# Sample-token attention on one core: one projection unit set ahead of the first turns, the other units one step earlier

## The chip, the cores and the metric

The kernel runs on one core of a Trainium2 chip. The core has TensorE (PE; its weight loads are shown apart as PEld), VectorE (DVE), ScalarE (ACT), GpSimd (POOL) and SyncE (SP), which here only issues DMAs. The metric is the device time of one execution in microseconds (us). Every time below is in us unless ns is written.

## The reference, cut to what matters

One decoder layer runs over a prompt of 1024 tokens and over 8 sample sequences of 8 new tokens (64 sample tokens). The part that matters here is the attention of the sample tokens against their cached windows, in three head groups, and the projection of the same normed tokens for a later stage:

```
proj = h @ w_in                     # q, k, v, HGRN2 f, i, q, out-gate, branch gates
for gi, (window, dil) in enumerate(ATT_GROUPS):         # (128,1), (512,4), (2048,16)
    kall = concatenate([kbuf, k]); vall = concatenate([vbuf, v])
    kg, vg = take(kall, idx), take(vall, idx)            # taps t, t-d, t-2d, ...
    s = einsum('bthd,btjhd->bthj', q, kg) * Dh**-0.5 + bias
    o = einsum('bthj,btjhd->bthd', softmax(s), vg)
```

Window 2048 holds only 1024 past rows, so the caches are 128, 512 and 1024 rows for each sequence. After that come the merge of the groups, the recurrence (which reads the projections q and out-gate), the output, and a mixture of single-neuron experts, which takes most of the time.

## The kernel before

The program is a list of stages, with a barrier of all engines between two stages (`pr.clear_semaphores`). The stage of this case is `attention_sample`; it lies between `project_attend` and `attention_merge`.

The stage does two things at once. The first is the attention. It runs in six groups n = 0 to 5: i (sequences 0 to 3, then 4 to 7) by g (the head group), n = i*3 + g. A group has four turns, one for each sequence b, numbered q = n*4 + b, 24 in all. In a turn PE transposes the sequence's keys into `ps_k` (L1091; 2 transposes for g = 0, 8 for g = 1 and 2), ACT copies them to `k_t` (L1146), and PE multiplies them with the queries into `ps_s` (L1101) and `ps_on` (L1104). After the four turns DVE adds the bias and takes the maximum (L1195 to L1203), ACT takes the exponential (L1152), PE transposes the probabilities (L1109) and multiplies them with the values (L1116), and DVE and POOL put the record out. This is one chain, group by group.

The second is filler for PE: the projection of 1024 columns (`C_ZQ` on) in 8 chunks c of 128 columns. A chunk is three units, numbered c*3 + u: 512 tokens, 512 tokens and 64 tokens, 24 in all. I call a unit of 512 tokens large and one of 64 tokens small, so units 2, 5, 8 and so on are small. A unit is 24 matmuls in `fill(q)` (L1073), in f16 with the weights split in a high and a low part: ACT makes the high part (`high(c)`, L1125), DVE the low part (`low(c)`, L1160), SP loads the weights (`load_weights(c)`, L1021) into two buffers, ACT empties a finished unit (`empty`, L1133), and SP stores a chunk (`store(c)`, L1025). Unit q stands in turn q, between the key transposes and the wait for the copy.

At the start of the stage SP loads the queries, keys and values of the new tokens (`new`, three DMAs, L1016) and then the weights of chunks 0 and 1. PE waits for the three loads and turns them in three rounds of four transposes (L1061), each handed to DVE for a copy to `new_tt` (L1170). Only then does PE run `pe.sem_inc(pv_done, 3)` (L1077), and SP waits for `pv_done` (L1036) before it issues the cache loads of group 0, and of groups 1 and 2 behind them. The caches of groups 3, 4 and 5 wait in the same way for the end of groups 0, 1 and 2. SP's program is one queue: weights of chunk n, store of chunk n - 3, wait, caches of group n; after group 5 it goes on with store(3), weights 6, store(4), weights 7.

ACT's program in turn q is: copy of the keys, `empty(q - 1)`, and in every third turn (q % 3 == 1) `high(q // 3 + 1)`; after the fourth turn it waits for the maximum and runs the exponential. `high(c)` waits for the weights of chunk c in SBUF; `empty` of a chunk's first unit waits until the chunk two before it is stored.

Of the kernel before, what the change touches and what calls it, by code (L numbers as in the profile page):

```python
# [21 lines left out]
P = 128  # L22
D = 1024
KD = D // P
SEQ = 1024
NB, NT = 8, 8
NS = NB * NT
TOK = SEQ + NS
# [4 lines left out]
GW = HPG * DH  # L33
# [939 lines left out]
def attention_sample(pr, h_hi, h_lo, w_v):  # L973
# [15 lines left out]
    with ExitStack() as cx:  # L989
# [22 lines left out]

        @block.sync
        def _(sp):
            for g in range(3):
                sp.dma_start(new[0:NS, :, g, :], t["proj_n"][SEQ:TOK, g * 3 * GW:(g + 1) * 3 * GW]  # L1016
                             .rearrange("s (j c) -> s j c", j=3)).then_inc(loaded, 16)
            def load_weights(c):
                if c >= 2:
                    sp.wait_ge(w_lo_done, c - 1)  # L1020
                sp.dma_start(zw[c % 2][:, :, :], w_v[:, :, C_ZQ + c * P:C_ZQ + (c + 1) * P]).then_inc(w_in[c % 2], 16)  # L1021

            def store(c):
                sp.wait_ge(emptied, (c + 1) * UNITS + 2)
                sp.dma_start(t["proj_t"][c * P:(c + 1) * P, :], z[c % 2][:, :]).then_inc(z_stored[c % 2], 16)  # L1025

            for c in range(2):
                load_weights(c)
            for i in range(2):
                for g in range(3):  # L1030
                    n = i * 3 + g
                    if n >= 2:
                        load_weights(n)
                    if n >= 3:
                        store(n - 3)
                    sp.wait_ge(pv_done, i * 3 + g + 1)  # L1036
                    for buf, name in ((kc, "k"), (vc, "v")):
                        src = t[f"cache_{name}{g}"][0].rearrange("b w h d -> b w (h d)")[bass.ds(i * 4, 4)]
                        if g == 0:
                            sp.dma_start(buf[g][:, :, :], src.rearrange("b p c -> p b c")).then_inc(kv_in[g], 16)  # L1040
                        elif g == 1:
                            sp.dma_start(buf[g][:, :, :], src.rearrange("b (p k) c -> p b (k c)", p=P)).then_inc(kv_in[g], 16)
                        else:
                            v = src.rearrange("b (u r) c -> u b (r c)", r=16)
                            for e in range(2):
                                sp.dma_start(buf[g][64 * e:64 * e + 64, :, :],
                                             v[:, :, e * 4 * GW:(e + 1) * 4 * GW]).then_inc(kv_in[g], 16)
            for c in range(6, CHUNKS):
                store(c - 3)
                load_weights(c)  # L1050
            for c in range(CHUNKS - 3, CHUNKS):
                store(c)
            for s in range(2):
                sp.wait_ge(z_stored[s], CHUNKS // 2 * 16)

        @block.tensor
        def _(pe):
            pe.wait_ge(loaded, 48)
            for g in range(3):
                for j in range(4):  # L1060
                    mm = nc.tensor.transpose(ps_k[:, 0, j * NS:(j + 1) * NS],  # L1061
                                             new[0:NS, j // 2, g, (j % 2) * P:(j % 2 + 1) * P], pr.c("ident")[0:NS, 0:NS])
                mm.then_inc(new_tr, 1)
                pe.wait_ge(new_t, g + 1)
            def fill(q):
                c, u, s = q // UNITS, q % UNITS, q // UNITS % 2
                a, e = u * 512, min(u * 512 + 512, TOK)
# [6 lines left out]
                                              start=(k == 0 and j == 0), stop=(k == KD - 1 and j == 2))  # L1074
                mm.then_inc(filled, 1)

            pe.sem_inc(pv_done, 3)  # L1077
            pe.sem_inc(scored, 2)
            for i in range(2):
                for g in range(3):  # L1080
# [4 lines left out]
                    for b in range(4):  # L1085
# [5 lines left out]
                                mm = nc.tensor.transpose(ps_k[:, hp, kb * P:(kb + 1) * P], kc[g][:, b, a:a + P],  # L1091
                                                         pr.c("ident"))
                        mm.then_inc(ktr, 1)
                        fill(q)
                        if b == 0:
                            pe.wait_ge(picked, n + 1)
                        pe.wait_ge(kt_done, q + 2)
# [22 lines left out]
        def _(act):  # L1120
# [18 lines left out]
            for i in range(2):  # L1139
                for g in range(3):  # L1140
                    n, w = i * 3 + g, NKB[g] * P
                    for b in range(4):
# [1 line left out]
                        act.wait_ge(ktr, q + 1)  # L1144
                        act.wait_ge(scored, q + 1)
                        nc.scalar.copy(k_t[b % 2][:, :, 0:w], ps_k[:, :, 0:w]).then_inc(kt_done, 1)  # L1146
                        if q:
                            empty(q - 1)
                        if q % UNITS == 1 and 2 <= q // UNITS + 1 < CHUNKS:
                            high(q // UNITS + 1)  # L1150
                    act.wait_ge(m_ready, n + 1)
                    nc.scalar.activation(prob[:, 0:w + NS], sc[:, 0:w + NS], ACT.Exp, bias=nb[:, :], scale=0.125,  # L1152
                                         accum_out=den[:, :]).then_inc(exp_done, 1)
            empty(CHUNKS * UNITS - 1)

        @block.vector
        def _(dve):
# [7 lines left out]
            for g in range(3):  # L1165
                nc.vector.memset(qbd[g][:, :, :, :, :], 0.0).then_inc(zeroed, 1)
            dve.wait_ge(zeroed, 5)
            for g in range(3):
                dve.wait_ge(new_tr, g + 1)
                nc.vector.tensor_copy(new_tt[:, :, g, :, :],  # L1170
# [2 lines left out]
            dve.sem_inc(t_done, 1)  # L1173
            dve.sem_inc(pt_ready, 1)
            dve.sem_inc(picked, 1)
            for c in range(2):
                low(c)
            for i in range(2):
                for g in range(3):
                    n, nk, w = i * 3 + g, NKB[g], NKB[g] * P  # L1180
# [4 lines left out]
                        cp = nc.vector.tensor_copy(qbd[g][e:e + 64, hp, :, h, :], new_tt[  # L1185
                            e:e + 64, 0, g, hp, bass.ds(i * 32, 32)].rearrange("p (b t) -> p b t", b=4))
                    cp.then_inc(qbd_done, 1)
                    if n in (1, 3, 4):
                        low({1: 2, 3: 5, 4: 6}[n])
                    dve.wait_ge(scored, n * 4 + 6)  # L1190
                    slope = pr.c("slope_s")[:, g:g + 1]
                    a = AT[f"pens0{g}"][0]
# [8 lines left out]
                    nc.vector.tensor_reduce(m8[:, :], sc[:, 0:w + NS], AX, ALU.max).then_inc(mstep, 1)  # L1201
                    dve.wait_ge(mstep, n * 2 + 2)
                    nc.vector.tensor_scalar(nb[:, :], m8[:, :], -0.125, None, ALU.mult).then_inc(m_ready, 1)  # L1203
                    if n in (1, 2, 4):
                        low({1: 3, 2: 4, 4: 7}[n])
                    dve.wait_ge(p_turned, n + 1)
                    nc.vector.tensor_copy(p_t[:, 0:nk + 1, :], ps_pt[:, 0:nk + 1, :]).then_inc(pt_ready, 1)

# [1561 lines left out]
```

## Time and profile before

| what | value |
|---|---|
| median of 3 runs | 4803.94 (4803.65 to 4811.72) |
| the profiled execution's own time | 4805.57 |
| its span, first to last instruction | 4803.8 |
| PE busy | 4403.3 (92%) |
| DVE, ACT, POOL busy | 2371.1, 1165.5, 998.9 |
| mean granted TensorE clock | 0.957 |

The span is what the trace covers; 1.8 lie around it. Busy shares are averages over all stages. The rows further down come from five views. A timeline row gives start, duration, engine, line, operation, output<-inputs, how many, and in brackets the idle time of the engine before it and what ended it; a matmul's duration overlaps the next one's start. A windows row gives for a stretch the busy time of each engine, the granted TensorE clock (1.00 is 2.4 GHz, 0.50 is 1.2 GHz), the DMA engines' share and GB/s. A lines row gives busy us and mean ns of a kind of instruction. A DMA row gives KB and the time from the start of the issue to the landing.

### The profile page before, as it was taken

Reading aid. Unit: us, or ns where it says so; the run is one execution under the profiler, and the core shown is the slowest. Engines: PE = TensorE matmul, PEld = TensorE weight load, DVE = VectorE, ACT = ScalarE, POOL = GpSimd, SP = SyncE. Lnnn points to the kernel's source line nnn. Section 1 sums busy time; section 2 is a strip of 40 time slices with the busy share of each in tenths; the row PEclk is TensorE's granted clock in tenths of the full one; section 3 lists DMA queues with packets and bytes.
Section 4 is the critical chain, followed back from the end, with each engine's and each line's share of the span. In section 5 each row is a group of like instructions: output and inputs, shape, how many; then the busy total and the mean of one; then the engine's idle time right before and its main releaser. Section 6 shows DMA issues by size and latency. Waiting matters only on the chain. (4 is left out here: it accounts for less than half of the span.)

```text
span 4803.8 us, 66976 instructions
## 1 busy us (share of the span) xinstructions
PE 4403.3 (92%) x26658; PEld 2287.5 (48%) x26658; DVE 2371.1 (49%) x4421; ACT 1165.5 (24%) x1691; POOL 998.9 (21%) x543
## 2 busy tenths in 40 slices
PE   4999686898678989999999989999999999999993
PEld 3675341566335445555555544444444444444441
DVE  4132112775453048999999255555555332332334
ACT  4233110342442023334434211011011111111113
POOL 0000000331020000000000065555555223223220
PEclk8999798997898999999999999999999999999996
DMA  5232625331632158899876787677676444444422
GB/s 180 87 111 70 180 74 190 120 100 56 232 105 88 53 149 234 259 280 283 242 214 205 197 163 150 142 148 147 144 148 131 94 102 91 96 101 90 101 60 85
DMA packets 1028830, 684.61 MB, mean 143 GB/s; under 512 B 847010, under 2 KB 926970, under 8 KB 1020347
## 3 DMA queue, kind: packets, MB, share of 16 engines
q1 hardware_dynamic: 1017860, 591.63, 48.6%
q10 hardware_dynamic: 4896, 71.31, 3.5%
q0 software_dynamic: 5824, 18.10, 1.0%
q8 instruction: 187, 3.06, 0.3%
q14 instruction: 63, 0.52, 0.0%
HBM read 438.53 MB, written 205.97 MB: 134 GB/s over the span
## 5 line engine op out<-in xcount | busy, mean ns | idle before, releaser
L2577 PE MATMUL ex_psy<-ex_vhi,ex_wboth 128*128 128x512 f16 x4352 | 1321.8, 379 | 12.4 <-issue 12.4
L2537 PE MATMUL ex_psa<-h_hi,ex_uth 128*128 128x512 f16 (+1 forms) x3072 | 878.2, 317 | 21.6 <-DMA ex_utl<-ex_ulo 20.1
L2537 PE MATMUL ex_psa<-h_lo,ex_uth 128*128 128x512 f16 (+1 forms) x3072 | 879.6, 317 | 0.0
L2577 PE MATMUL ex_psy<-ex_vlo,ex_wboth 128*128 128x512 f16 x2304 | 873.9, 379 | 0.0
L2263 POOL TENSOR_SCALAR ex_v<-ex_v 128x1024 f32<-128x1024 f32 x128 | 409.1, 3196 | 2201.6 <-DMA ex_v<-in_peer_v_dram 2201.6
L2537 PE MATMUL ex_psa<-h_hi,ex_utl 128*128 128x512 f16 (+1 forms) x3072 | 866.2, 317 | 0.0
L2577 PEld LDWEIGHTS ex_psy<-ex_vhi,ex_wboth 128*128 128x128 f16 x4352 | 426.1, 98 | 521.7 <-issue 14.1
L2518 DVE TENSOR_TENSOR ex_acc<-ex_acc,ex_psy 128x512 f32<-128x512 f32 x558 | 376.9, 684 | 513.5 <-PE ex_psy L2577 513.1
L2289 ACT ACTIVATE ex_wa<-ex_psa 128x512 f32<-128x512 f32 (+1 forms) x384 | 178.5, 472 | 1063.1 <-PE ex_psa L2537 968.5
L2537 PEld LDWEIGHTS ex_psa<-h_hi,ex_uth 128*128 128x128 f16 x3072 | 292.3, 98 | 262.4 <-DMA ex_utl<-ex_ulo 20.6
L2507 DVE SCALAR_TENSOR_TENSOR ex_wa<-ex_wa,ex_gate 128x1088 f32<-128x1088 f32 x128 | 194.1, 1516 | 442.7 <-ACT ex_wa L2289 421.8
L2537 PEld LDWEIGHTS ex_psa<-h_hi,ex_utl 128*128 128x128 f16 x3072 | 291.3, 98 | 242.1 <-issue 0.8
L2537 PEld LDWEIGHTS ex_psa<-h_lo,ex_uth 128*128 128x128 f16 x3072 | 291.0, 98 | 238.9 <-issue 0.6
L2348 ACT ACTIVATE ex_wboth<-ex_wa 128x1088 f16<-128x1088 f32 x128 | 142.1, 1110 | 886.9 <-DVE ex_wa L2507 867.9
L2577 PEld LDWEIGHTS ex_psy<-ex_vlo,ex_wboth 128*128 128x128 f16 x2304 | 225.5, 98 | 266.8 <-issue 0.6
L2271 POOL TENSOR_TENSOR ex_vlo<-ex_v,ex_vhi 128x1024 f16<-128x1024 f32 x128 | 291.7, 2279 | 10.9
L2509 DVE TENSOR_TENSOR ex_wboth<-ex_wa,ex_wboth 128x1024 f16<-128x1024 f32 x128 | 171.7, 1342 | 152.7 <-ACT ex_wboth L2348 152.7
L2369 DVE SCALAR_TENSOR_TENSOR ex_ulo<-ex_u,ex_uhi 128x1024 f16<-128x1024 f32 x128 | 158.1, 1235 | 158.4 <-ACT ex_uhi L2283 157.3
L2299 ACT ACTIVATE rt_stage<-rt_psg 128x1024 f32<-128x1024 f32 x136 | 139.2, 1023 | 326.0 <-PE rt_psg L2561 326.0
L582 PE MATMUL pa_ps_f<-pa_whi,h_hi 128*128 128x384 f16 (+3 forms) x576 | 196.5, 341 | 22.0 <-DVE pa_wlo L725 22.0
L582 PE MATMUL pa_ps_f<-pa_wlo,h_hi 128*128 128x384 f16 (+3 forms) x576 | 196.0, 340 | 0.0
L582 PE MATMUL pa_ps_f<-pa_whi,h_lo 128*128 128x384 f16 (+3 forms) x576 | 196.0, 340 | 0.0
(358 smaller groups left out, 5634.6 us busy)
## 6 DMA issues: line engine op xcount, KB each, us to landing
gate_all<-rt_stage ACTq DMA_DIRECT2D x34, 2048.0 KB, 7.9
ex_gate<-gate_all SPq DMA_DIRECT2D x128, 544.0 KB
ex_u<-in_peer_u_dram SPq DMA_DIRECT2D x128, 512.0 KB, 4.9
ex_v<-in_peer_v_dram SPq DMA_DIRECT2D x128, 512.0 KB, 7.9
act_all<-ex_wa SPq DMA_DIRECT2D x80, 544.0 KB, 3.5
ex_wa<-act_all SPq DMA_DIRECT2D x80, 544.0 KB, 3.8
ad_w<-in_ada_w_dram SPq DMA_DIRECT2D x8, 2048.0 KB, 10.0
pa_w<-in_w_in_dram SPq DMA_DIRECT2D x10, 1024.0 KB, 7.7
```

Of the source, the lines that this page charges most:

```text
L582: mm = nc.tensor.matmul(ps_f[u % 2][0:rows, 0:cw], h[:, k, m * P:m * P + rows], x[s][:, k, 0:cw], start=(k == 0 and e == 0), stop=(k == KD ...
L2263: nc.gpsimd.tensor_scalar(v[s][:, :], v[s][:, :], SPLIT, None, ALU.mult).then_inc(v_sc, 1)
L2271: nc.gpsimd.tensor_tensor(v_lo[k][:, :], v[s][:, :], v_hi[k][:, :], ALU.subtract).then_inc(v_lo_done, 1)
L2289: nc.scalar.activation(wa[s][:, a:e], ps_a[:, bank_of(c, s):bank_of(c, s) + e - a], ACT.Gelu_apprx_tanh, scale=1.0 / SPLIT).then_inc(gelu_ ...
L2299: nc.scalar.activation(stage[m % 2][:, :, q * BT:(q + 1) * BT], ps_g[:, :, :].rearrange("p t e -> p e t"), ACT.Copy, scale=1.0 / GSCALE).t ...
L2348: nc.scalar.activation(w_both[k][:, 0:TOK], wa[s][:, :], ACT.Copy).then_inc(w_hi_done, 1)
L2369: V.scalar_tensor_tensor(u_lo[s][:, :, :].rearrange("p k d -> p (k d)"), u[s][:, :], SPLIT, u_hi[s][:, :, :].rearrange("p k d -> p (k d)") ...
L2507: V.scalar_tensor_tensor(wa[s][:, :], wa[s][:, :], WSCALE, gate[s][:, :], ALU.mult, ALU.mult).then_inc(w_done, 1)
L2509: V.tensor_tensor(w_both[k][:, TOK + NS:], wa[s][:, 0:SEQ], w_both[k][:, 0:SEQ], ALU.subtract)
L2518: V.tensor_tensor(part, part, ps_y[n % YB][:, :], ALU.add).then_inc(added, 1)
L2537: mm = nc.tensor.matmul(ps_a[:, at:at + e - a], x[s][:, k, :], h[:, k, a:e], start=(k == 0 and j == 0), stop=(k == KD - 1 and j == 2))
L2577: mm = nc.tensor.matmul(ps_y[n % YB][:, :], w, v_[:, a * 512:(a + 1) * 512], start=(j == 0), stop=(j == len(mms) - 1))
```

## The change

Unit 0 of the projection is run ahead of PE's three rounds over the new tokens, and turn q now runs unit q + 1; turn 23 has none. SP issues the weights of chunk 0 first, then the three loads of the new tokens, then the weights of chunk 1. DVE makes `low(0)` ahead of its three copies and `low(1)` behind them. ACT empties unit q in turn q, and `high(2)` to `high(7)` stand in turns 3, 6, 9, 12, 15 and 18 instead of 4, 7, 10, 13, 16 and 19. On DVE `low(4)` moves from behind the maximum of group 2 to that group's start.

```diff
         def _(sp):
-            for g in range(3):
-                sp.dma_start(new[0:NS, :, g, :], t["proj_n"][SEQ:TOK, g * 3 * GW:(g + 1) * 3 * GW]
-                             .rearrange("s (j c) -> s j c", j=3)).then_inc(loaded, 16)
             def load_weights(c):
...
+            load_weights(0)
+            for g in range(3):
+                sp.dma_start(new[0:NS, :, g, :], t["proj_n"][SEQ:TOK, g * 3 * GW:(g + 1) * 3 * GW]
+                             .rearrange("s (j c) -> s j c", j=3)).then_inc(loaded, 16)
+            load_weights(1)
+
...
-            for c in range(2):
-                load_weights(c)
...
         def _(pe):
-            pe.wait_ge(loaded, 48)
-            for g in range(3):
-                for j in range(4):
-                    mm = nc.tensor.transpose(ps_k[:, 0, j * NS:(j + 1) * NS],
-                                             new[0:NS, j // 2, g, (j % 2) * P:(j % 2 + 1) * P], pr.c("ident")[0:NS, 0:NS])
-                mm.then_inc(new_tr, 1)
-                pe.wait_ge(new_t, g + 1)
             def fill(q):
...
+            fill(0)
+            pe.wait_ge(loaded, 48)
+            for g in range(3):
+                for j in range(4):
+                    mm = nc.tensor.transpose(ps_k[:, 0, j * NS:(j + 1) * NS],
+                                             new[0:NS, j // 2, g, (j % 2) * P:(j % 2 + 1) * P], pr.c("ident")[0:NS, 0:NS])
+                mm.then_inc(new_tr, 1)
+                pe.wait_ge(new_t, g + 1)
             pe.sem_inc(pv_done, 3)
             pe.sem_inc(scored, 2)
...
                         mm.then_inc(ktr, 1)
-                        fill(q)
+                        if q + 1 < CHUNKS * UNITS:
+                            fill(q + 1)
...
                         nc.scalar.copy(k_t[b % 2][:, :, 0:w], ps_k[:, :, 0:w]).then_inc(kt_done, 1)
-                        if q:
-                            empty(q - 1)
-                        if q % UNITS == 1 and 2 <= q // UNITS + 1 < CHUNKS:
+                        empty(q)
+                        if q % UNITS == 0 and 2 <= q // UNITS + 1 < CHUNKS:
                             high(q // UNITS + 1)
...
-            empty(CHUNKS * UNITS - 1)
...
             dve.wait_ge(zeroed, 5)
+            low(0)
...
-            for c in range(2):
-                low(c)
+            low(1)
...
-                    if n in (1, 3, 4):
-                        low({1: 2, 3: 5, 4: 6}[n])
+                    if 1 <= n <= 4:
+                        low((2, 4, 5, 6)[n - 1])
...
-                    if n in (1, 2, 4):
-                        low({1: 3, 2: 4, 4: 7}[n])
+                    if n in (1, 4):
+                        low({1: 3, 4: 7}[n])
```

## Rows read from the trace of the kernel before

**Rows 1.** Windows view, the whole stage.
```profile
498.80:750.90 252.10, 201.61 (x1140) 101.83 (x1140) 38.64 (x94) 40.49 (x68) 3.25 (x6) 0.87 0.40 113
```

**Rows 2.** Timeline of PE, start of the stage.
```profile
504.37 0.69 PE L1061 MATMUL as_ps_k<-const,as_new 64*128 64x64 f32 x4 [18.37 <-DMA as_new<-proj_n]
513.65 0.69 PE L1091 MATMUL as_ps_k<-const,as_k 128*128 128x128 f32 x2 [6.10 <-DMA as_v<-in_cache_v_dram]
```

**Rows 3.** Timeline of SP, start of the stage.
```profile
498.87 1.95 SPq L1016 DMA_DIRECT2D as_new<-proj_n  x3
508.13 0.37 SPq L1040 DMA_DIRECT2D as_k<-in_cache_k_dram  x1
510.19 0.77 SPq L1021 DMA_DIRECT2D as_zw<-in_w_in_dram  x1
```

**Rows 4.** DMA view: weights issued at 549.93, at 500.86, and at 510.19.
```profile
as_zw<-in_w_in_dram SPq DMA_DIRECT2D x1, 512.0 KB, 4.9
...
as_zw<-in_w_in_dram SPq DMA_DIRECT2D x1, 512.0 KB, 5.1
...
as_zw<-in_w_in_dram SPq DMA_DIRECT2D x1, 512.0 KB, 15.9
```

**Rows 5.** Timeline of PE, group 1: first products of turns 4, 5 and 6.
```profile
553.22 1.90 PE L1101 MATMUL as_ps_s<-as_kt,as_qbd 128*32 128x512 f32 x4
...
557.48 1.90 PE L1101 MATMUL as_ps_s<-as_kt,as_qbd 128*32 128x512 f32 x4 [0.40 <-ACT as_kt L1146]
...
565.74 1.90 PE L1101 MATMUL as_ps_s<-as_kt,as_qbd 128*32 128x512 f32 x4
```

**Rows 6.** Windows view of line 1073 alone (PE, PEld, clock, DMA): unit 1.
```profile
522.90:528.20 5.30, 5.20 (x24) 2.35 (x24) 1.00 1.10 255
```

**Rows 7.** Timeline of SP and ACT, groups 3 and 4.
```profile
633.19 0.43 SPq L1021 DMA_DIRECT2D as_zw<-in_w_in_dram  x1
...
655.50 0.45 ACT L1152 ACTIVATE as_prob<-as_sc,as_nb 128x192 f32<-128x192 f32 x1 [6.68 <-DVE as_nb L1203]
...
663.66 1.06 ACT L1125 ACTIVATE as_zwhi<-as_zw 128x1024 f16<-128x1024 f32 x1
```

**Rows 8.** Lines view by shape, whole stage: the weights' low parts.
```profile
L1160 DVE SCALAR_TENSOR_TENSOR as_zwlo<-as_zw,as_zwhi 128x1024 f16<-128x1024 f32 x8 | 9.7, 1221 | 19.9 <-ACT as_zwhi L1125 19.5 <-DVE as_newt L1170 0.3
```

**Rows 9.** Windows view: before turn 0; turn 0; turns 1 to 3; turns of group 3.
```profile
508.00:510.00 2.00, 0.00 (x0) 0.00 (x0) 1.66 (x3) 0.75 (x1) 0.00 (x0) 0.50 0.15 26
...
513.60:521.95 8.35, 8.30 (x27) 3.35 (x27) 0.00 (x0) 0.37 (x1) 0.00 (x0) 0.66 1.03 412
521.95:536.45 14.50, 14.50 (x104) 8.11 (x103) 0.00 (x0) 2.24 (x6) 0.00 (x0) 1.00 1.05 240
...
631.70:653.40 21.70, 21.70 (x128) 11.00 (x129) 1.23 (x1) 3.68 (x9) 0.31 (x1) 0.92 1.02 226
```

**Rows 10.** Windows view: first transpose to last product of groups 1, 2, 4, 5.
```profile
544.20:574.00 29.80, 29.39 (x153) 14.52 (x153) 1.23 (x1) 7.56 (x10) 0.41 (x1) 0.90 0.37 113
590.79:614.84 24.05, 23.65 (x152) 12.99 (x152) 0.00 (x0) 6.17 (x9) 0.34 (x1) 0.93 0.57 216
...
660.29:690.06 29.77, 29.37 (x152) 14.55 (x152) 1.23 (x1) 7.56 (x10) 0.34 (x1) 0.90 0.05 20
706.85:730.89 24.04, 23.64 (x152) 12.99 (x152) 0.00 (x0) 5.22 (x8) 0.32 (x1) 0.93 0.07 25
```

**Rows 11.** Timeline of ACT and PE in turn 23.
```profile
729.83 1.01 ACT L1146 COPY as_kt<-as_ps_k 128x1024 f32<-128x1024 f32 x1 [6.75 <-PE as_ps_k L1091]
...
730.89 1.90 PE L1101 MATMUL as_ps_s<-as_kt,as_qbd 128*32 128x512 f32 x4 [0.40 <-ACT as_kt L1146]
```

**Rows 12.** DMA view: weights issued at 633.19, then weights issued at 649.23.
```profile
as_zw<-in_w_in_dram SPq DMA_DIRECT2D x1, 512.0 KB, 22.6
...
as_zw<-in_w_in_dram SPq DMA_DIRECT2D x1, 512.0 KB, 10.3
```

**Rows 13.** Windows view, DMA rate in group 3.
```profile
652.00:654.00 2.00, 2.00 (x14) 1.09 (x13) 0.00 (x0) 0.00 (x0) 0.00 (x0) 1.00 1.07 359
```

## The prediction

> **What bounds the kernel now.** I read the page first: PE is busy 92% of the span, but that is an average, and the change touches one stage only. The windows view gives that stage [rows 1]: 252.10 from its first DMA issue to the first of the next stage, PE busy 201.61 of it at a mean granted clock of 0.87. So about 50 of the stage are PE idle time. Nothing behind the stage overlaps it (there is a barrier), so whatever the stage gains or loses the kernel gains or loses.
>
> The timelines then show what the stage consists of. It is one chain: loads of the new tokens, three rounds on PE and DVE, cache loads, six groups of four turns with a tail each. At the start PE does nothing until the new tokens have landed (504.37, idle 18.37) [rows 2]; its three rounds end in `pv_done`, on which SP issues the first cache load at 508.13 [rows 3], and PE waits again until the keys and values of group 0 have landed, 513.65, idle 6.10 [rows 2]. This is the part to look at: two waits of PE in the first 15 us, of which the second begins only when PE itself has finished the rounds. From 508.13 to 513.65, 5.52, PE has no work while the projection's weights of chunk 0 have been in SBUF since 500.86 + 5.1 = 505.96 [rows 4].
>
> In the turns themselves PE is the bound, with one exception. Three starts of first products in group 1 give the length of a turn by its unit [rows 5]: turn 5, small unit, lasts 557.48 - 553.22 = 4.26 and ends in an idle 0.40 on ACT's copy of the keys; turn 6, large unit, 565.74 - 557.48 = 8.26 and no idle. The matmuls of a large unit take 5.20 at the full clock [rows 6], but a turn with one is only 4.00 longer than one with a small unit, since the small one lies partly under the wait for the copy.
>
> **The change part by part.** All times are of the profiled execution: span 4803.8, own time 4805.57, median of the runs 4803.94. I work out a difference and set it on the median; on its own time the execution would come out at 1.6 more.
>
> (1) *The weights of chunk 0 first on the queue.* They are issued at 498.87 instead of 500.86. Landing takes 4.9 where only other loads' ends are on the queue and 5.1 behind the three loads of the new tokens [rows 4]. I take 4.9, since nothing is ahead of it: 503.8. The two ends are so near that I widen them to 4.4 to 5.3. The new tokens' loads come one issue later (some 0.65, 1.95 / 3 [rows 3]) and now have 512 KB ahead of them; they landed by 504.37 [rows 2] and may land 2.5 later. PE needs them only after unit 0, which ends near 514, so this costs nothing; without that cover it would be those 2.5.
>
> (2) *High and low part of chunk 0.* ACT needs 1.06 [rows 7], DVE 1.22 [rows 8]: 503.8 + 1.06 + 1.22 and some 0.05 for the two handovers is 506.1. DVE's memsets are done by then, and the three copies that `low(0)` now stands ahead of wait for PE anyway.
>
> (3) *Unit 0 ahead of the rounds.* PE starts it at 506.1 instead of standing idle. The granted clock is 0.50 at that point [rows 9]. Turn 0 shows what a large unit costs from such a start: 8.35 for two transposes, the unit and the handover, at a mean clock of 0.66 [rows 9], so about 8.0 for the unit. The turns of group 3 hold three large units and a small one like group 0's and start at the slow clock too; they take 21.70, group 0's 8.35 + 14.50 = 22.85 [rows 9]. So such a start can be 1.1 cheaper when the clock rises earlier. I take 8.0 (a range of 6.9 to 8.5): unit 0 ends at 514.1. The unit's other instructions go with it: `empty(0)` on ACT stays in turn 0.
>
> The three rounds took 508.13 - 504.37 = 3.76 up to the cache load's issue [rows 2, 3]. They are mostly handovers and DVE copies; at the full clock, which unit 0 has brought about, I take 3.3 (between 2.8 and 3.8). The cache load is then issued at 514.1 + 3.3 = 517.4, against 508.13: 9.3 later. This is the heart of the case. Unit 0 does fill an idle PE, but `pv_done` now stands behind unit 0 in PE's program, so all cache loads of the stage's start are queued behind it: SP waits at L1036 with the caches of groups 0, 1 and 2 and the weights of chunk 2 behind it, and PE waits for the first of these. The second idle, 5.52, is not filled; it stands unshortened behind the unit. Front: **+9.3** (7.5 to 10.5).
>
> On this part a rule of the Trainium skill bears. The rows show the clock at 0.50 before turn 0 [rows 9], after PE had waited, and the first large unit paying for it. The Trainium skill, "TensorE: Matmul & The Clock Gate", section "HAM oscillation — how this bites in real kernels", says that bursts of matmuls parted by waits for DMA start at the slow clock each time, and advises against cutting work up like this. By this rule the change adds one cold burst: unit 0 costs 8.0 and not 5.2, and unit 1 in turn 0 is cold again. Without the rule (all but one burst at the full clock) the front would be +6.5, and the sum 2.8 less.
>
> (4) *The turns.* The number of units in turns falls by one large one (unit 0), and each other moves up. Group 0 had large, large, small, large and gets large, small, large, large; group 3 likewise keeps three large and one small. The others: group 1 goes from three large (first one large) to two, first one small; group 2 the other way; group 4 from three to two; group 5 from small, large, large, small to large, large, small, none. The windows of the groups as they are [rows 10] give 29.80 for a group that begins with a large unit and has three, 24.05 for one that begins with a small one and has two. So group 1 -5.75, group 2 +5.75, group 4 -5.75. Group 5 is not shown as such. Turn 23 without a unit: the transposes release the copy at 729.83, it takes 1.01, and the products start at 730.89 [rows 11]; the small unit lies wholly under this copy, so none costs the same as small: 0. Its sequence large, large, small, none is then 29.80 - 4.00 = 25.80, against 24.04: +1.76. Sum of the turns: -5.75 + 5.75 - 5.75 + 1.76 = **-3.99**, which is one large turn turned into one of the short ones. The phase at which the clock rises can move each of these by up to 1.1, so -6 to -2.
>
> (5) *`high` one turn earlier.* In turns 3, 6, 9, 12, 15 and 18 ACT now waits for weights before it goes on. Five have room. Chunk 2 lands 15.9 after its issue at 510.19 [rows 3, 4], 526.1, which is 12.4 after turn 0's start; turn 3 begins at least 22.85 - 8.35 = 14.5 after it [rows 9]. Chunks 3, 4, 5 and 7 have more room than this by the timeline. Chunk 6 has none. It is issued at 633.19 behind four cache loads of 1 MB, and lands 22.6 later at 655.79 [rows 7, 12]. ACT was done with turn 15 at 655.50 - 6.68 = 648.82 and idle until the exponential of group 3 at 655.50 [rows 7]. Before, `high(6)` ran at 663.66. Now it stands ahead of that exponential: ACT waits until 655.79, takes 1.06, and the exponential starts at 656.88, 1.38 late. The issue of these loads and the turns of group 3 both hang on the end of group 2, so the relation stays. Queued behind this wait are only the exponential, PE's transposes of the probabilities and so the group's tail. **+1.4** (0 to 2.5). `empty(15)`, ahead of it, waits for store(3), which the queue holds just ahead of these weights, so it is not what ends last.
>
> (6) *The rest.* `low(4)` earlier on DVE stands where DVE waits for the turns of its group anyway; the last `empty` leaves the end of the stage, where it lay beside the tail; both 0. Turn 23's shorter work leaves PE idle 0.7 more ahead of group 5's tail; if the clock fell earlier for it, some 1.
>
> Sum: +9.3 - 4.0 + 1.4 = **+6.7**. Predicted: 4803.94 + 6.7 = 4810.6.
>
> **The rivals.** *A, clearly slower.* The weights of chunk 6 land later than now, because store(4) and the weights of chunk 7 (544 and 512 KB) are issued some 6 us sooner: `empty(14)` and `low(5)` come a turn earlier, while the cache loads still hold the queue. If the DMA engines serve them beside chunk 6, then at 359 GB/s [rows 13] 1.08 MB push it back by up to 3.0. It decides from the point where chunk 6 lands after 655.50 - 1.06 = 654.4; each us beyond delays group 3's tail by one. The price is 3.0 on top, and with a front at its upper end of 10.5 the time is 6.7 + 3.0 + 1.2 = +10.9, 4814.8. For it speaks that the engines' share is 1.07 there [rows 13]; against it that chunk 6 and 7 land in the order of their issue, 655.79 and 649.23 + 10.3 = 659.5 [rows 7, 12].
>
> On this the Trainium skill, "DMA: Bandwidth & Descriptors", section "Queues, rings and completion order", says that the engines take descriptors in ring order but that completion is not first in, first out for an issuing engine. By its first half chunk 6 keeps its landing and the sum stands; by its second a landing can slip past the later ones, as in rival A.
>
> *B, the clock helps.* The clock rises early in unit 0 (6.9 instead of 8.0), and the units at the groups' starts fall better: front +8.2, turns -5.5, exponential +1.4 gives +4.1; if unit 0 also left the clock up until turn 0, 2.8 less again: +1.3, 4805.2. Against the latter: some 5.5 of idle PE before turn 0, and 0.50 after the same wait now.
>
> *C, faster.* The cache loads are not on the path of the start, or land faster than 5.5 because the queue is quieter, and unit 0 is free. Then only the turns count: -4.0 + 1.4 = -2.6, 4801.3. For it: the weights of chunk 1 are long done when the caches come. Against it: PE's first key transposes wait for this DMA alone [rows 2], and SP's issue hangs on `pv_done` in the code. This would still be within 0.2%.
>
> *D, the change doesn't do what it says.* Unit 0 would start late, since its weights or their low part hold it (a landing of 5.1 or more, or DVE still at its memsets). Each us is one more for the cache loads. It is in the range of the front.
>
> **How the numbers follow.** Forecast 4810.6, chance 0.60; A 0.17; B 0.16; C 0.03; D 0.04, at about 4812. 0.2% of 4804 is 9.6, about what a measurement of this kernel can tell from no change; the three runs of before alone lie 8 apart. The forecast's own terms end to end give +1.5 to +11. For 8 in 10 I leave out C and what lies beyond A: 4803.5 to 4816. Slower by over 9.6 takes A and the top of the forecast and of D: 0.17 + 0.05 + 0.01 = 0.23. Faster by over 9.6: nothing above reaches it, 0.02. Same: 0.75.
>
> **What would show it.** In the changed trace: SP's first cache load some 18.5 behind the stage's first issue instead of 9.3; PE busy from about 7 behind it, with 24 matmuls, 12 or so at the slow clock; an unchanged idle of some 5.5 before the first key transposes; groups 1 and 4 near 24 and group 2 near 29.8 from first transpose to last product, group 5 near 25.8; `high(6)` ahead of group 3's exponential with ACT waiting for a DMA, and that exponential 1.4 later behind its maximum. The prediction is wrong if the cache loads are issued at 508 as before, if the idle before turn 0 shrinks, or if a large turn's saving is 5.2 and not 4.0.

## The result and the profile after

The changed kernel's median is 4816.09 (4811.65 to 4821.1) against 4806.72 (4802.24 to 4815.15) for the kernel before in the same rounds, 20 runs of each: ratio 1.0019, interval 1.0013 to 1.0026, so +9.4 (+6.2 to +12.5). It is slower, by just less than the 0.2% (9.6) up to which I had called a result "same". The forecast was +6.7 as a difference; the 4810.6 stood on a median of three runs of before. The profiled execution took 4816.16, its span is 4814.5.

I read the windows view first, as before: the stage from its first DMA issue to the next stage's first, then group 1 from first transpose to last product.

```profile
498.40:757.77 259.37, 202.90 (x1140) 101.35 (x1140) 38.81 (x94) 40.61 (x68) 3.25 (x6) 0.86 0.39 110
551.14:576.23 25.09, 24.69 (x153) 13.25 (x153) 1.15 (x1) 6.17 (x9) 0.40 (x1) 0.89 0.46 137
```

The stage takes 259.37 against 252.10 [rows 1], 252.05 if both ends are read from the issues: +7.3. PE does the same 1140 matmuls and is busy 1.3 longer; the other 6 are idle time. Where it went, with the stage cut at PE's first key transposes of each group (the front runs from the stage's first issue to those of group 0):

| | front | group 0 | 1 | 2 | 3 | 4 | 5 to the stage's end | stage |
|---|---|---|---|---|---|---|---|---|
| before | 14.78 | 30.56 | 46.58 | 40.91 | 28.59 | 46.56 | 44.07 | 252.05 |
| after | 22.41 | 30.33 | 42.68 | 46.69 | 31.60 | 41.19 | 44.47 | 259.37 |
| difference | +7.63 | -0.23 | -3.90 | +5.78 | +3.01 | -5.37 | +0.40 | +7.32 |

The front, in the timeline of SP:

```profile
498.40 0.38 SPq L1018 DMA_DIRECT2D as_zw<-in_w_in_dram  x1
...
515.41 0.37 SPq L1041 DMA_DIRECT2D as_k<-in_cache_k_dram  x1
```

of ACT:

```profile
503.01 1.06 ACT L1128 ACTIVATE as_zwhi<-as_zw 128x1024 f16<-128x1024 f32 x1 [14.20 <-DMA as_zw<-in_w_in_dram]
```

and of PE:

```profile
505.46 0.61 PE L1067 MATMUL as_ps_z<-h_hi,as_zwhi 128*128 128x512 f16 x1 [20.12 <-DVE as_zwlo L1161]
...
508.84 0.41 PE L1067 MATMUL as_ps_z<-h_hi,as_zwlo 128*128 128x512 f16 x1
...
512.42 0.46 PE L1075 MATMUL as_ps_k<-const,as_new 64*128 64x64 f32 x4
...
520.81 0.69 PE L1093 MATMUL as_ps_k<-const,as_k 128*128 128x128 f32 x2 [5.98 <-DMA as_v<-in_cache_v_dram]
```

The first cache load is issued 17.01 behind the stage's first issue, against 9.26 before [rows 3], and PE is then idle 5.98 for it, as it was idle 6.10 before [rows 2]. The unit sits ahead of the gate and the wait behind the gate is as long as ever. The row at 508.84 is the first matmul at the full clock: the clock rose 3.4 into the unit, after eight slow matmuls.

The end of group 3, in the timeline of ACT:

```profile
655.46 0.37 ACT L1149 COPY as_kt<-as_ps_k 128x256 f32<-128x256 f32 x1 [5.83 <-PE as_ps_k L1093]
663.68 0.60 ACT L1136 ACTIVATE as_z<-as_ps_z 128x512 f32<-128x512 f32 x1 [7.85 <-DMA proj_t<-as_z]
665.25 1.06 ACT L1128 ACTIVATE as_zwhi<-as_zw 128x1024 f16<-128x1024 f32 x1 [0.98 <-DMA as_zw<-in_w_in_dram]
666.22 0.44 ACT L1154 ACTIVATE as_prob<-as_sc,as_nb 128x192 f32<-128x192 f32 x1
```

and of PE:

```profile
660.53 0.62 PE L1104 MATMUL as_ps_s<-as_kt,as_qbd 128*32 128x128 f32 x4
...
666.80 0.69 PE L1112 MATMUL as_ps_pt<-const,as_prob 128*128 128x128 f32 x2 [5.43 <-ACT as_prob L1154]
668.01 1.10 PE L1119 MATMUL as_ps_on<-as_v,as_pt 128*32 128x256 f32 x8 [0.52 <-DVE as_pt L1208]
```

The exponential starts 5.69 behind the last turn's products; before it was 655.50 - 653.40 = 2.10 [rows 7, 9]. ACT stood first on `empty(15)` for store(3), then on `high(6)` for the weights.

Of the timed +9.4, the stage accounts for 7.3, which lies inside the interval of the timing. Where the other 2 lie stays open. From the first load of the later stage `mo_mix` to the end the thirteen traces differ by several us (3505.6 to 3511.7), in no order that follows the edits. Over the twelve changed kernels of this study, among them four whose stage is shorter than before's, the difference of the timed medians lies above the stage's difference each time, by 0.3 to 3.9 and by 1.6 on average. The stage of the one trace of before is not shown to be off by that: from turn 0 to the stage's end it takes 237.27, and the two kernels that leave the turns as they were (experiments 9 and 10) take 237.42 and 236.92.

### The profile page after: what moved, and what is told of

Its sections match the earlier page's. It is cut to its first block and busy times, and to the rows that moved or that the text cites. A ratio compares the mean times of both kernels' runs of the same rounds, so it can differ in the third digit from the quotient of the medians.

```text
span 4814.5 us, 66976 instructions
## 1 busy us (share of the span) xinstructions
PE 4408.0 (92%) x26658; PEld 2287.8 (48%) x26658; DVE 2370.7 (49%) x4421; ACT 1164.7 (24%) x1691; POOL 997.0 (21%) x543
```

## Experiments

The theory: the front costs what it does since `pv_done`, the gate of the cache loads, stands behind unit 0 in PE's program; the turns give back one large turn (some 4); group 3's exponential pays for loads that are not there. Rivals: that the front is due to the new order of the queue or of DVE's work; that the loss in group 3 is the clock's or the turns' and not the wait's; that turns gain less and something else is late. "Front" below is always the time from the stage's first issue to the first key transposes.

**1. The gate ahead of the unit.**

```diff
+            pe.sem_inc(pv_done, 3)
             fill(0)
             pe.wait_ge(loaded, 48)
...
-            pe.sem_inc(pv_done, 3)
             pe.sem_inc(scored, 2)
```

> The changed kernel with one edit: PE runs `pe.sem_inc(pv_done, 3)` first, ahead of unit 0, so SP may issue the first cache loads right behind the weights of chunk 1. In the changed kernel turn 0's transposes start 22.4 us behind the stage's first issue (520.81 - 498.40), in the kernel before 14.8. Theory G (the order of `pv_done` behind unit 0 holds the cache loads): the first cache load is issued about 3 us behind the first issue instead of 17.0, has landed before the rounds end, and turn 0 starts when the rounds end, about 17.1 behind, 5.3 sooner; PE has then not idled, so the first turn takes 6.3 and not 8.1. Stage 259.4 - 5.3 - 1.7 = 252.4, kernel within 1 us of the kernel before. Theory C (the front's cost is the cold clock of an additional burst): turn 0 keeps its start within 1 us, and at most 2 us go. Theory Q (the queue: the caches take their bandwidth whenever they are issued, and now they delay the weights and new tokens): turn 0 starts no sooner than 20 behind, since the new tokens or chunk 1 land later.

Measured: front 18.97 (-3.44 against the change), stage 255.43 (+3.4 against before), time 4811.2, ratio 1.001 (1.0001 to 1.0019). The timeline of PE at turn 0:

```profile
517.14 0.66 PE L1093 MATMUL as_ps_k<-const,as_k 128*128 128x128 f32 x2 [2.78 <-DVE as_qbd L1186]
```

The wait for the caches no longer ends last, so the gate was its cause. But PE is now idle 2.78 for DVE, which makes `low(1)` and group 0's query copies behind the rounds. That work had been hidden under the 5.98. Experiment 8 takes it up. So theory G held for the gate and missed the size. The front is 1.9 longer than expected, for that idle, and the stage 3.0, since turn 0 then began at the slow clock and took 8.62 (517.14 to the next key transposes at 525.76), not 6.3.

**2. The unit behind the gate and the rounds.** `fill(0)` moved to behind the two `sem_inc`.

> The changed kernel with unit 0 behind the three rounds and behind `pv_done`, so it runs while PE waits for the first caches. Theory G: the rounds end about 10 us behind the first issue (0.5 later than before, the new tokens being second on the queue), the caches are issued then, unit 0 runs from there for 7 to 8.3 us, and turn 0 starts when it ends, 17.5 to 18.5 behind, 4 to 5 sooner than in the changed kernel, with the clock up (first turn 6.3). Stage 253 to 254, kernel +1 to +2 on the kernel before. Theory C: turn 0 starts where it does in the changed kernel or the gain is only the 1.7 of the warm first turn.

Measured: front 19.92, group 0 26.90 (3.4 shorter than the change's), stage 252.71 (+0.7), time 4807.72, ratio 0.9999 (0.999 to 1.0008). The timeline of PE:

```profile
506.83 0.69 PE L1074 MATMUL as_ps_k<-const,as_new 64*128 64x64 f32 x4 [21.31 <-DMA as_new<-proj_n]
...
518.69 0.38 PE L1093 MATMUL as_ps_k<-const,as_k 128*128 128x128 f32 x2
```

No idle at turn 0: the unit fills the wait for the caches, runs on some 2.7 past their landing (issue at 510.50, and 5.5 as before, against 518.69), and hands group 0 a clock that is up. Against that, the rounds start 8.06 behind the stage's first issue instead of 5.5, since the new tokens' loads are behind the weights. This is the "without that cover it would be those 2.5" of step 1. The front came out 1.4 later than the top of what was expected, the gain over the change being 2.5 and not 4 to 5: the first cache load went out at 11.73 and not at 10, and the unit took 7.9 (510.83 to 518.69). The stage is 6.7 shorter than the change's with only the place of one unit different: 2.5 in the front, 3.4 in group 0, and 0.7 net in the later groups, whose work is the same. That settles what the unit ahead of the gate costs.

**3. `high(6)` back behind group 3's exponential.**

```diff
+                        if q == 15:
+                            continue
                         empty(q)
...
+                    if n == 3:
+                        empty(15)
+                        high(6)
```

> The changed kernel with ACT's `empty(15)` and `high(6)` moved from turn 15 to behind the exponential of group 3. In the changed kernel that exponential starts 3.6 us behind its maximum (666.22 against 662.6) because ACT waits for the store of chunk 3 (663.68) and the weights of chunk 6 (665.25). Theory H (this wait is on the chain): the exponential starts 0.05 behind its maximum, group 3 from its first transpose to that of group 4 falls from 31.6 to 28.0, and the stage from 259.4 to 255.8; kernel 3.6 less than the changed one. Theory N (the tail of group 3 is held by something else, say PE's clock or the picked record): group 3 stays above 31, the kernel stays at that of the changed one.

Measured: group 3 26.92 (-4.68), group 4 42.54 (+1.35), stage 256.83 (-2.5), time 4813.26, ratio 1.0017 (1.0008 to 1.0026). In ACT's timeline the exponential now waits for the maximum alone:

```profile
664.37 0.45 ACT L1156 ACTIVATE as_prob<-as_sc,as_nb 128x192 f32<-128x192 f32 x1 [6.80 <-DVE as_nb L1209]
```

The loss in group 3 is the wait's. It is 4.7 there and not 3.6, the rest being the slow clock after PE's idle 5.43. Group 4 gives 1.35 back: in the changed kernel its first products took 2.33 (below), here 2.97, as the clock rose later in it; the part behind its last products is 0.7 longer too (17.55 against 16.85).

```profile
672.32 2.97 PE L1104 MATMUL as_ps_s<-as_kt,as_qbd 128*32 128x512 f32 x4
```

**4. Store 3 and the weights of chunk 6 ahead of group 5's caches.**

```diff
+                    if n == 5:
+                        store(3)
+                        load_weights(6)
                     sp.wait_ge(pv_done, i * 3 + g + 1)
...
-            for c in range(6, CHUNKS):
+            for c in range(7, CHUNKS):
```

> The changed kernel with SP's store(3) and weights of chunk 6 moved ahead of the wait for group 2's end and of the cache loads of group 5. ACT's program is as in the changed kernel. Theory H: both have landed long before turn 15, so `high(6)` runs in turn 15 without a wait for a DMA and group 3 takes 28.0 instead of 31.6; the stage 255.8, kernel 3.6 less than the changed one, as with the late `high`. If instead ACT is held by the instructions' place and not by the queue, group 3 stays at 31.6. The caches of group 5 land as before.

Measured: group 3 26.91, group 4 42.47, stage 255.58 (-3.8), time 4814.22, ratio 1.0013 (1.0004 to 1.0022). ACT's timeline:

```profile
656.02 1.06 ACT L1131 ACTIVATE as_zwhi<-as_zw 128x1024 f16<-128x1024 f32 x1
...
662.44 0.45 ACT L1157 ACTIVATE as_prob<-as_sc,as_nb 128x192 f32<-128x192 f32 x1 [5.36 <-DVE as_nb L1207]
```

The weights are there in turn 15 and nothing waits. This run also weighs the turns by themselves: from turn 0 to the stage's end it takes 233.18, before 237.27, so the turns give **-4.09**, and the wait in the changed kernel costs 236.96 - 233.18 = **+3.78**. The time moved less than the stage (-1.9 against -3.8), within the width of the two intervals, so the sizes here are the traces', not the timing's.

**5. The old order of the queue.** In the changed kernel the three loads of the new tokens stand ahead of both weights again.

> The changed kernel with SP's old order: the three loads of the new tokens first, then the weights of chunks 0 and 1. Theory G (unit 0 is what PE does first and everything behind it moves with it): the weights of chunk 0 land about 7.1 us behind the first issue instead of 4.6, unit 0 starts at 9.5 instead of 7.1, the first cache load is issued at 19.5 instead of 17.0 and turn 0 starts at 24.9 instead of 22.4. Stage 259.4 + 2.5 = 261.9, kernel 2.5 more than the changed one. Theory Q (the queue order is of no account, since the new tokens then come sooner): turn 0 within 0.5 of 22.4.

Measured: front 25.39 (+2.98), stage 262.59 (+3.2), time 4819.83, ratio 1.0032 (1.0019 to 1.0044); turn 0 still begins with an idle of 6.01 for the caches' values. So the new queue order is a gain of 3 where unit 0 is ahead of the rounds. The rival that blamed it for the front falls.

**6. Unit behind the gate, old queue**, and **7. the same with chunk 6's weights early** (the edits of 2 and 5, then of 2, 4 and 5).

> The units one step earlier, but unit 0 behind the rounds and `pv_done`, and SP's old order. With the new order the same placing had the new tokens landed 8.1 us behind the first issue, the first cache load at 11.7 and turn 0 at 19.9. Theory G: the rounds start at 5.5 and the first cache load is issued at 9.3, as in the kernel before; unit 0 takes the 5.5 of the wait and 2 to 2.8 more, so turn 0 starts at 17.0 to 17.6 with the clock up. Stage 252.7 - 2.5 = 250.2, against 252.05 before; kernel 1 to 2 less than the kernel before. Theory Q: turn 0 stays at 19.9 or the stage at 252.7.

> The kernel labelled z1_behind_old_queue with store(3) and the weights of chunk 6 ahead of group 5's cache loads. Theory H: ACT has no wait for a DMA in turn 15, the exponential of group 3 follows its maximum at once, and the stage is 3.8 less than that of z1, 246.4, as it was between the changed kernel and the same edit on it. Against the kernel before: 252.05 - 246.4 = 5.7 less in the stage, kernel about 4801, ratio 0.9988. If the gains do not add (the clock falls otherwise), the stage is 248 to 250.

Measured: 6: first cache load 12.62 behind the first issue, front 20.34, stage 252.69, time 4809.63, ratio 1.0002 (0.9993 to 1.0011). 7: front 20.69, stage 250.29, time 4806.58, ratio 1.0001 (0.9992 to 1.001). The first expectation missed: the gate should have opened as early as before, at 9.3. PE's and DVE's timelines of 6:

```profile
510.27 0.69 PE L1074 MATMUL as_ps_k<-const,as_new 64*128 64x64 f32 x4 [3.81 <-DVE as_newt L1172]
```

```profile
508.65 1.23 DVE L1161 SCALAR_TENSOR_TENSOR as_zwlo<-as_zw,as_zwhi 128x1024 f16<-128x1024 f32 x1 [4.30 <-ACT as_zwhi L1128]
```

I had left `low(0)` ahead of DVE's three copies. With the old queue the weights land last, DVE waits for them, and the rounds wait for DVE. The order of the queue and the place of `low(0)` have to be chosen together: the old order with `low(0)` ahead of the copies puts this 3.81 into the rounds, and with `low(0)` behind them (experiment 11) the wait is gone. The new order with `low(0)` behind was not run. Between 7 and 6 the early weights bring 2.4, not the 3.8 of experiment 4: group 3 is 3.0 shorter (28.57 against 31.56) and group 2 1.5, but group 4 is 1.5 longer (42.69 against 41.23), as in experiments 3 and 4. Group 3 did not become as short as there (26.91), since in 7 it started at the slow clock (its turns took 21.68, against 20.02 in 6).

**8. Gate first, and `low(1)` behind group 0's query copies.** Experiment 1 with the DVE work that ended its idle taken out of the way.

```diff
-            low(1)
...
-                    if 1 <= n <= 4:
-                        low((2, 4, 5, 6)[n - 1])
+                    if n <= 4:
+                        low((1, 2, 4, 5, 6)[n])
```

> The changed kernel with `pv_done` first (as in x1_caches_first) and with DVE's `low(1)` behind the query copies of group 0 instead of ahead of them. In x1 turn 0 started 19.0 us behind the first issue, released by those copies after an idle of 2.78, of which `low(1)` is 1.2. Theory D (with the cache wait gone the next late thing is DVE's chain of `low(1)` and the copies): turn 0 starts 1.15 sooner, at 17.8, idle 1.6. Rival K (the caches themselves are late then and the copies only came last): turn 0 stays at 19.0 and is released by a DMA. Stage 255.4 - 1.2 = 254.2, up to 1.5 less if the clock stays up in the shorter wait.

Measured: front 17.87 (1: 18.97), stage 255.53, time 4811.58, ratio 1.001 (1.0001 to 1.0019). PE's timeline at turn 0:

```profile
516.20 0.66 PE L1093 MATMUL as_ps_k<-const,as_k 128*128 128x128 f32 x2 [1.64 <-DVE as_qbd L1185]
```

The idle fell by 1.14, `low(1)`'s 1.22 [rows 8]: DVE was what ended it. The stage did not follow: groups 0 and 1 took 0.96 longer than in 1. Of this 0.57 is turn 0 (9.19 against 8.62). It started sooner, but the first fast matmul came 23.8 behind the stage's first issue (522.14), as in 1 (23.7, 521.86), so 13 of its unit's 24 matmuls were slow and not 10. The other 0.4 stays open.

**9. The gate first in the kernel before**, and **10. with both low parts behind group 0's query copies.** No unit is moved.

```diff
+            pe.sem_inc(pv_done, 3)
             pe.wait_ge(loaded, 48)
...
-            pe.sem_inc(pv_done, 3)
             pe.sem_inc(scored, 2)
```

> The kernel before with one edit: PE runs `pe.sem_inc(pv_done, 3)` first, so the caches of groups 0 to 2 are issued right behind the weights. In x1_caches_first the keys and values of group 0 had landed 12.1 us behind the first issue. Theory G with D: turn 0 no longer waits for a DMA but for DVE: rounds end at 9.1, then `low(0)` and `low(1)` (2.36) and the query copies (0.74), so it starts at 12.8 instead of 14.8; the rest of the stage is as before: 252.05 - 2.0 = 250.1. Theory Q (early caches only take the bandwidth of the weights and the new tokens): turn 0 at 14 or later. The kernel is 1 to 2 us below the kernel before, hardly more than the timing tells.

> The kernel labelled y1_before_caches_first with DVE's query copies of group 0 ahead of `low(0)` and `low(1)`. The next late thing is then the landing of group 0's values, 12.1 behind the first issue: turn 0's transposes start there, 0.7 sooner, unit 0 can start at once since `low(0)` ends by 11.5. Stage 249.4. If the clock is what decides (a shorter wait, a faster first turn), up to 1.5 less.

Measured: 9: front 12.54, stage 249.96, time 4807.61, ratio 0.9997 (0.9988 to 1.0006). 10: front 12.21, stage 249.13, time 4805.71, ratio 0.9995 (0.9986 to 1.0004). PE's timeline at turn 0, in 9:

```profile
512.65 0.66 PE L1091 MATMUL as_ps_k<-const,as_k 128*128 128x128 f32 x2 [3.92 <-DVE as_qbd L1185]
```

and in 10:

```profile
511.68 0.69 PE L1091 MATMUL as_ps_k<-const,as_k 128*128 128x128 f32 x2 [3.39 <-DMA as_v<-in_cache_v_dram]
```

Moving the gate alone is worth 2.1 in the stage, 2.9 with the low parts out of the way. The wait for the caches then runs beside the wait for the new tokens, and once DVE's work is out of the way the DMA is again what ends it.

**11. Everything put right in the changed kernel**: old queue, gate first, rounds, then unit 0, `low(0)` behind the rounds' copies, `low(1)` behind group 0's query copies, chunk 6's weights early.

> The units one step earlier with all covers given: SP's old order, `pv_done` first, unit 0 behind the rounds, DVE's three copies first, then `low(0)`, the query copies, `low(1)`; store(3) and the weights of chunk 6 ahead of group 5's caches. The rounds end at 9.1, `low(0)` at 10.6, unit 0 takes 7.2 from there, and turn 0 starts at 17.9 with the clock up (3.1 later than before, its first turn 2.0 shorter). The turns give 3.3 to 4 as in the changed kernel, the exponential of group 3 has no wait. Stage 252.05 + 3.1 - 2.0 - 3.6 = 249.5. Rival: the gains of the turns are eaten by the clock in the groups' tails: stage 251 to 252.

Measured: front 17.52, group 0 27.68, stage 249.17 (-2.9), time 4806.61, ratio 0.9999 (0.999 to 1.0008). It is as good as 10, which moves no unit at all (249.13): the moved units add nothing to it that the stage shows. No version beats the kernel before by what the timing can tell.

## Why the prediction was right and where it was off

The direction and the mechanism of the front held. The closeness of the sum is luck: the stage was predicted at +6.7 and found at +7.3, but the front was put 1.7 too high and the wait for chunk 6 2.4 too low, and the turns' term, right as a sum, is made of four errors of 1.4 to 1.7 that cancel.

- **(1) Landing.** 4.9 said; 503.01 - 498.40 = 4.6. The missing cover for the new tokens was put at 2.5 and experiment 2 showed just that.
- **(2) High and low.** 2.3 said, 505.46 - 503.01 = 2.45: right to 0.1.
- **(3) Unit 0 and the rounds: the term mis-sized.** 8.0 for the unit, 6.96 found (505.46 to 512.42); 3.3 for the rounds, 2.99 found. I took the start of turn 0 as the model, where twelve matmuls were slow, though the turns of group 3 [rows 9] showed that a start can be 1.1 cheaper; here it was eight. With the 0.3 of step 1 the front came out at +7.63 and not +9.3, just above the lower end of 7.5. That the wait behind the gate stays whole was right: from the issue to the first key transposes 520.81 - 515.41 = 5.40, where 5.52 was said.
- **(4) Turns: right in sum, by luck.** -3.99 said, -4.09 by experiment 4. There groups 1 and 4 gave 4.16 and 4.09 and not 5.75, group 3 gave 1.68 and not 0, and group 5 lost 0.38 and not 1.76; only group 2, +5.73, was as said. In the changed kernel itself the windows from first transpose to last product, forecast near 24, 29.8, 24 and 25.8 for groups 1, 2, 4 and 5, are 25.09 (above), 28.64, 24.34 and 24.61 (below). Group 2's +5.78 against a forecast of 5.75 is therefore 4.59 in its turns and 1.19 behind its last products.

  Group 1 gave 3.90: it begins with a small unit, and the clock rose so late that its first products took 3.07 (row below) where they took 1.90 before [rows 5]; the part behind its last products is 0.8 longer as well (17.59 against 16.79, at a mean clock of 0.81 against 0.90). Group 5's last turn without a unit did come out as long as one with a small unit, 737.91 - 733.66 = 4.25, as worked out from [rows 11]; but its first turn, with a large unit, took 7.85 (713.30 to 721.15) where group 1's had taken 9.02 (544.20 to 553.22, [rows 5, 10]).

  The step that failed is the use of one window for every group of its kind: the same work took up to 1.2 more or less by the moment at which the clock rose. The range of -6 to -2 allowed for that.

The windows view of groups 2, 4 and 5 in the changed kernel:

```profile
593.82:622.46 28.64, 28.24 (x153) 13.95 (x153) 1.22 (x1) 6.24 (x9) 0.35 (x1) 0.94 0.47 181
672.11:696.45 24.34, 23.94 (x153) 13.11 (x153) 1.15 (x1) 6.17 (x9) 0.34 (x1) 0.92 0.06 25
713.30:737.91 24.61, 23.11 (x128) 11.62 (x128) 0.00 (x0) 5.22 (x8) 0.32 (x1) 0.93 0.06 25
```

The timeline of PE in the changed kernel, groups 1, 4 and 5:

```profile
554.29 3.07 PE L1104 MATMUL as_ps_s<-as_kt,as_qbd 128*32 128x512 f32 x4
...
675.25 2.33 PE L1104 MATMUL as_ps_s<-as_kt,as_qbd 128*32 128x512 f32 x4
...
713.30 1.58 PE L1093 MATMUL as_ps_k<-const,as_k 128*128 128x128 f32 x8 [2.08 <-issue]
721.15 1.90 PE L1104 MATMUL as_ps_s<-as_kt,as_qbd 128*32 128x512 f32 x4
...
733.66 1.90 PE L1104 MATMUL as_ps_s<-as_kt,as_qbd 128*32 128x512 f32 x4 [0.40 <-ACT as_kt L1149]
...
737.91 1.90 PE L1104 MATMUL as_ps_s<-as_kt,as_qbd 128*32 128x512 f32 x4 [1.10 <-ACT as_kt L1149]
```

- **(5) `high(6)`: the other mis-sized term.** +1.4 said, with a range to 2.5; the exponential waits 3.6 and the stage pays 3.8. "So the relation stays" was the step that failed: the loads and the turns do hang on the same event, but the turns' length from it had changed. Measured from group 3's first transposes, the landing moved by 0.6 (24.7 against 24.1), but the maximum came 1.7 sooner: the turns of group 3 took 660.53 - 640.51 = 20.02 and not 21.70 [rows 9], because the group started at full clock (which rests on where group 2's slow stretch fell, see the last section). A shorter chain against a fixed landing is a longer wait: 1.4 + 0.6 + 1.7 = 3.7. The remark that store(3) does not end last was right by 1.6 (663.7 against 665.2), though most of ACT's idle is put down to it.
- **(6) The rest at 0.** Not shown by itself. That +7.63 - 4.09 + 3.78 gives +7.3 is no proof, since the last two terms are both differences against experiment 4; the place of `low(4)` and the end of the stage lie inside the -4.09.

The rivals. *A*: chunk 6 did land later, by 0.6 and not 3.0, and the landings of this stage's weights and stores kept the order of their issues in all thirteen traces; this is as the first half of the rule cited from the Trainium skill ("DMA: Bandwidth & Descriptors", "Queues, rings and completion order") would have it. No run here shows the second half, which leaves the order of landing open. The high price came by another way than A's. *B*: the unit at 6.96 was as B had it; the clock did not stay up until turn 0, where the first transposes took 0.69. *C* fell: the caches are on the path, as experiments 1 and 9 show. *D* fell: unit 0 started 7.06 behind the stage's first issue, where 7.2 was said.

On the clock, unit 0 began at the slow clock behind its wait of 20.12, and turn 0 behind its 5.98, so the sum with these cold bursts was the nearer one, and unit 0's cost 1.0 less than I had put. The Trainium skill, "TensorE: Matmul & The Clock Gate", "HAM oscillation — how this bites in real kernels", expects a slow start of each such burst; here the trace agrees for both. The start of group 3, at the full clock behind an idle of 2.08, is no case of it, since the profile shows no wait for a DMA there.

## What to carry to other kernels

Before a unit of work is put into an idle stretch, look at who releases the stretch: if the engine that idles also opens the gate for what it waits for, work placed ahead of the gate delays the gate and fills nothing; the same work behind it costs what it overshoots. When a chain gets faster, each load that it meets at a fixed time becomes a longer wait, so slack must be recomputed from the new lengths on both sides. And before units are moved, try the gate alone: here it brought the stage 2.1, and 2.9 with two pieces of DVE work behind the query copies, as much as the repaired version with every unit moved (2.9). None of these is faster than the kernel before by what the timing can tell.

## What the runs showed of the hardware

The windows view of two stretches of the changed kernel, at group 3's start and at its tail:

```profile
640.00:642.00 2.00, 1.49 (x8) 0.86 (x9) 0.38 (x3) 1.04 (x3) 0.54 (x1) 1.00 0.97 225
...
666.00:668.00 2.00, 0.69 (x2) 0.29 (x2) 0.42 (x1) 0.75 (x3) 0.00 (x0) 0.50 0.14 37
```

I had not expected group 3 to start at the full clock (1.00), when in the trace of before its turns ran at a mean of 0.92 [rows 9], the first of them slow:

```profile
631.97 0.63 PE L1073 MATMUL as_ps_z<-h_hi,as_zwhi 128*128 128x512 f16 x1
```

There a large unit's first matmul takes 0.63; in the changed kernel it takes this:

```profile
640.51 0.41 PE L1093 MATMUL as_ps_k<-const,as_k 128*128 128x128 f32 x2 [2.08 <-issue]
640.76 0.38 PE L1067 MATMUL as_ps_z<-h_hi,as_zwhi 128*128 128x512 f16 x1
```

The wait before it was an idle 2.08 in both. What differs is where the slow stretch of group 2's tail fell. The windows from group 2's last products to group 3's first transposes, before and in the changed kernel:

```profile
614.84:631.70 16.86, 10.87 (x54) 4.98 (x54) 5.64 (x14) 1.32 (x3) 0.23 (x1) 0.90 0.04 5
622.46:640.51 18.05, 12.07 (x54) 5.28 (x54) 4.50 (x13) 0.87 (x2) 0.23 (x1) 0.81 0.04 7
```

Before, this tail ran at a mean clock of 0.90 and group 3's first turn, 7.20 long (631.70 to 638.90), at 0.76. In the changed kernel the tail is 1.19 longer at 0.81, and the first turn takes 5.52 (640.51 to 646.03) at 1.00. What the tail pays the first turn gets back: together they take 24.06 before and 23.57 after. Experiments 6 and 7 show the same two cases with the same units, 18.09 + 5.52 = 23.61 and 16.64 + 7.18 = 23.82. What decides between the cases was not settled.

The time from the first matmul of a burst to the rise of the clock was not fixed either: 3.4 in unit 0 here, 5.6 in turn 0 of the kernel before (first fast matmul at 519.25). It moves single groups by 1 to 2 without any change in their work, as much as many of the edits above.

A weights load of 512 KB took 4.6 at the head of the queue and 23.2 behind 4 MB of caches and a store of 544 KB, as in the DMA view of the changed kernel (issues at 498.40, 641.33 and 642.00):

```profile
as_zw<-in_w_in_dram SPq DMA_DIRECT2D x1, 512.0 KB, 4.6
...
proj_t<-as_z SPq DMA_DIRECT2D x1, 544.0 KB, 22.3
as_zw<-in_w_in_dram SPq DMA_DIRECT2D x1, 512.0 KB, 23.2
```
